# Loading x in two token halves, with statistics per half and the first products on half 0

**Profiler page.** One profiled execution on the slowest core, in us unless ns is written; L12 is line 12 of the kernel. 1 busy time (PEld: TensorE's weight loads), 2 busy tenths in 40 slices (PEclk: granted clock), 3 DMA queues, 4 the chain that ended last, 5 costly groups with the idle time before them and its releaser, 6 DMA issues.

```text
span 1083.7 us, 11257 instructions; the slowest of 8 cores (1050.8 to 1083.7 us)
## 1 busy us (share of the span) xinstructions
PE 1053.5 (97%) x4616; PEld 830.7 (77%) x4616; DVE 545.0 (50%) x673; ACT 318.6 (29%) x391; POOL 188.7 (17%) x93
## 2 busy tenths in 40 slices
PE   3999999999999999999999999999999999999997
PEld 2788888888888888888888888888886535578886
DVE  5863334333343355333442343043763698597886
ACT  4323111012110233011211121266732104267774
POOL 0003112212121203221222122221500420000000
PEclk9888888999999999999999999999999999998887
DMA  9662432134521335315211211112027976889960
GB/s 291 239 213 98 135 117 78 48 110 136 173 83 54 117 117 175 97 39 172 62 59 39 59 39 59 39 59 96 8 77 246 304 254 193 249 275 313 331 230 20
DMA packets 41093, 149.02 MB, mean 138 GB/s; under 512 B 4561, under 2 KB 4689, under 8 KB 41042
## 3 DMA queue, kind: packets, MB, share of 16 engines
q1 hardware_dynamic: 40320, 146.29, 42.7%
q10 hardware_dynamic: 722, 2.01, 0.6%
HBM read 147.76 MB, written 0.52 MB: 137 GB/s over the span
## 4 chain that ended last, share of the span: by engine, by line
PE 95%; DVE 2%; DMA 1%; ACT 1%; SPq 0%; issue 0%; DVEq 0%; ACTq 0%
PE psum L608 45%; PE psum L657 23%; PE psum L564 15%; PE psum L710 8%; DMA x_res<-in_x 1%; PE psum L722 1%; PE psum L782 1%; PE psum L570 1%; DVE w_low L1381 0%; PE psum L738 0%; PE psum L852 0%; PE psum L756 0%; SPq L493 0%; PE psum L757 0%; PE psum L799 0%
## 5 line engine op out<-in xcount | busy, mean ns | idle before, releaser
L522 POOL TENSOR_TENSOR w_low<-raw,w_high 128x1024 fp32r<-128x1024 f32 x62 | 151.7, 2447 | 597.6 <-ACT w_high L1007 597.6
L608 PE MATMUL psum<-h_high,w_high 128*128 128x512 f32 x704 | 223.5, 399 | 2.1 <-ACT h_high L1030 1.3
L608 PE MATMUL psum<-h_high,w_low 128*128 128x512 f32 x704 | 223.0, 399 | 0.0
L608 PE MATMUL psum<-h_low,w_high 128*128 128x512 f32 x704 | 219.8, 399 | 0.0
L1007 ACT ACTIVATE w_high<-raw 128x1024 fp32r<-128x1024 f32 x146 | 153.0, 1055 | 187.5 <-PE psum L657 154.3
L608 PEld LDWEIGHTS psum<-h_high,w_high 128*128 128x128 f32 x704 | 136.6, 194 | 32.5 <-issue 3.6
L608 PEld LDWEIGHTS psum<-h_low,w_high 128*128 128x128 f32 x704 | 136.9, 194 | 28.3
L608 PEld LDWEIGHTS psum<-h_high,w_low 128*128 128x128 f32 x704 | 136.8, 194 | 28.2
L1425 DVE TENSOR_TENSOR fg_plain<-fg_plain,psum 128x1024 f32<-128x1024 f32 x22 | 26.9, 1221 | 257.3 <-PE psum L608 256.9
L1313 DVE CUSTOM_DVE_ANT_0 ada_raw<-ada_raw,cond,cols 128x1024 f32<-128x1024 f32 x72 | 128.2, 1789 | 11.8 <-ACT cond L1013 9.5
L1433 DVE SCALAR_TENSOR_TENSOR x_res<-psum,gate,x_res 128x1024 f32<-128x1024 f32 x48 | 61.6, 1283 | 143.0 <-PE psum L657 142.9
(11 more groups left out here) (270 smaller groups left out, 953.5 us busy)
## 6 DMA issues: line engine op xcount, KB each, us to landing
raw<-in_stream SPq DMA_DIRECT2D x198, 512.0 KB, 6.8
ada_raw<-in_ada SPq DMA_DIRECT2D x72, 512.0 KB, 5.9
x_res<-in_x SPq DMA_DIRECT2D x8, 512.0 KB, 14.3
b_rows<-in_b_rows ACTq DMA_DIRECT2D x1, 512.0 KB, 8.1
c_pad<-in_c_pad ACTq DMA_DIRECT2D x1, 512.0 KB, 5.3
gain_row<-in_gain_row ACTq DMA_DIRECT2D x1, 512.0 KB, 3.5
out<-own_out SPq DMA_DIRECT2D x2, 256.0 KB, 2.2
b_in<-in_b_in ACTq DMA_DIRECT2D x1, 256.0 KB, 4.8
```

The costliest lines, as they stand in the source:

```text
L522: pool.tensor_tensor(low_, raw[RAW[u]][:, :], high.bitcast(F32), ALU.subtract).then_inc(S["w_low_pool"], 1)
L608: last = pe.matmul(bank(to + half), w[:, rows], x[:, k, HALF * half:HALF * half + HALF], start=(k == 0 and part == 0), stop=(k == KD - 1 a ...
```

**Starting point.**

| | us |
|---|---|
| median of 2 runs | 1105.62 (1085.64 to 1125.61) |
| profiled execution | 1085.56 |
| its span on core 3, the slowest | 1083.7 |
| spans of cores 0 and 1 | 1050.8, 1052.1 |
| spans of cores 4 to 7 | 1061.6 to 1062.6 |
| mean granted clock, core 3 / core 0 / core 4 | 0.949 / 0.996 / 0.976 |
| TensorE busy on core 3 | 1053.5 (97%) |
| VectorE, ScalarE, GpSimd busy | 545.0, 318.6, 188.7 |

**Computes.**

```python
mod = silu(c) @ w_ada + b_ada            # shifts sh1.., scales sc1.., gates gt1..
h = rms_norm(x, g_ffn1) * (1 + sc1) + sh1
x = x + 0.5 * gt1 * ((silu(h @ w1_a) * (h @ w3_a)) @ w2_a)
...                                      # token mixer, second feed-forward layer, last norm
def rms_norm(x, g):
    return x * rsqrt(mean(x * x, axis=-1) + EPS) * g
```

**Change tried.** x is loaded in 16 pieces of 512 tokens instead of 8 of 1024: after two tiles of w_ada the 8 pieces of half 0, then weight units 0 and 1 and two tiles of w_ada, then the 8 pieces of half 1, units 2 and 3, and the rest of w_ada. Each half has its own squares, root, reciprocal, diagonal and spread. TensorE sums the squares of half 0 over all 8 tiles with one-column products accumulated in PSUM; of half 1 it takes tiles 0 to 3 singly and 4+5 and 6+7 as pairs added by VectorE. Tiles 0 and 1 of h are scaled and split in halves of 512 tokens; the products of units 0 to 2 on half 0 stand ahead of those on half 1. From tile 2 on, all is in full width, as before. The products of the first layer are the same in number.

```diff
--- before.py
+++ after.py
@@ -139,7 +139,7 @@
 
 RAW, RAW_BEFORE = slots(RAW_FROM, RAW_UNTIL, range(N_UNITS), RAW_FREE)
 SPLIT, SPLIT_BEFORE = slots(SPLIT_FROM, SPLIT_UNTIL, SPLIT_UNITS)
-RAW_COUNT = [sum(RAW[v] == RAW[u] and v not in SHARED for v in range(u + 1)) + (RAW[u] >= len(RAW_FROM) - KD) for u in range(N_UNITS)]
+RAW_COUNT = [sum(RAW[v] == RAW[u] and v not in SHARED for v in range(u + 1)) + (RAW[u] >= len(RAW_FROM) - 2 * KD) for u in range(N_UNITS)]
 
 
 def split_while():
@@ -389,9 +389,9 @@
             for name in names:
                 S[name] = sem(name)
 
-        x_then_raw_loaded = [sem(f"x_then_raw_loaded{m}") for m in range(KD)]
-        x_loaded = x_then_raw_loaded
-        raw_loaded = [sem(f"raw_loaded{n}") for n in range(len(RAW_FROM) - KD)] + x_then_raw_loaded
+        x_then_raw_loaded = [sem(f"x_then_raw_loaded{m}") for m in range(2 * KD)]
+        x_loaded = [x_then_raw_loaded[0:KD], x_then_raw_loaded[KD:2 * KD]]
+        raw_loaded = [sem(f"raw_loaded{n}") for n in range(len(RAW_FROM) - 2 * KD)] + x_then_raw_loaded
         ada_loaded = [sem(f"ada_loaded{n}") for n in range(ADA_EARLY + ADA_RING)]
         named("cols_loaded", "cond_loaded", "b_loaded", "c_loaded", "stored", "consts", "cond_full", "cond_ready",
               "ada_used", "mod_added", "act_step", "dve_step",
@@ -487,16 +487,18 @@
                 n, m = ADA_TILES[p]
                 sp.dma_start(ada_raw[ADA_SLOT[p]][:, :], a["ada"][ADA_ORDER[n], m]).then_inc(ada_loaded[ADA_SLOT[p]], 16)
 
-            for p in range(4):
-                ada(p)
-            for m in range(KD):
-                sp.dma_start(x_res[:, m, :], a["x"][:, m, :]).then_inc(x_loaded[m], 16)
-            for m in range(2):
-                weight(2 * m)
-                weight(2 * m + 1)
-                ada(2 * m + 4)
-                ada(2 * m + 5)
-            for p in range(8, 2 * KD):
+            for half in range(2):
+                t = slice(HALF * half, HALF * half + HALF)
+                if half == 0:
+                    ada(0)
+                    ada(1)
+                for m in range(KD):
+                    sp.dma_start(x_res[:, m, t], a["x"][:, m, t]).then_inc(x_loaded[half][m], 16)
+                weight(2 * half)
+                weight(2 * half + 1)
+                ada(2 * half + 2)
+                ada(2 * half + 3)
+            for p in range(6, 2 * KD):
                 ada(p)
             for u in STREAM[EARLY_UNITS:]:
                 weight(u)
@@ -572,24 +574,31 @@
             pe.wait_ge(S["consts"], 4)
             pe.wait_ge(S["cond_loaded"], 16)
             for half in range(2):
-                last = pe.matmul(bank(4 + half), ones[0:1, :], cond_row[:, HALF * half:HALF * half + HALF], start=True, stop=True)
+                last = pe.matmul(bank(6 + half), ones[0:1, :], cond_row[:, HALF * half:HALF * half + HALF], start=True, stop=True)
             last.then_inc(S["cond_full"], 1)
 
-            pe.wait_ge(S["x_squared"], KD - 2)
-            keep_warm(6, 1)
-            pe.wait_ge(S["x_squared"], KD - 1)
-            keep_warm(7, 1)
-            for half in range(2):
-                pe.wait_ge(S["x_summed"], half + 1)
+            keep_warm(8, 1)
+
+            def square_sums(half, m, first, last_):
+
                 for j in range(4 * half, 4 * half + 4):
-                    last = pe.matmul(bank(0)[:, j:j + 1], square_sum[:, j * P:(j + 1) * P], ones[:, 0:1], start=True, stop=True)
-            last.then_inc(S["stat_full"], 1)
-            keep_warm(6, 1)
-
-            for half in range(2):
+                    last = pe.matmul(bank(5 - half)[:, j:j + 1], h_plain[:, m, j * P:(j + 1) * P], ones[:, 0:1],
+                                     start=first and j == 4 * half, stop=last_ and j == 4 * half + 3)
+                if last_:
+                    last.then_inc(S["stat_full"], 1)
+
+            def spread_rstd(half):
+
                 pe.wait_ge(S["diagonal_ready"], half + 1)
                 pe.matmul(bank(6 + half), ones[:, :], diagonal[:, 4 * half:4 * half + 4, :].rearrange("p j c -> p (j c)"),
                           start=True, stop=True).then_inc(S["rstd_full"], 1)
+
+            for m in range(KD):
+                pe.wait_ge(S["x_squared"], m + 1)
+                square_sums(0, m, m == 0, m == KD - 1)
+            pe.wait_ge(S["cond_ready"], 1)
+            keep_warm(5, 1)
+            spread_rstd(0)
 
             def up(i, gate_, f):
 
@@ -611,29 +620,53 @@
 
             def first_ups():
 
-                pe.wait_ge(S["root_done"], 1)
-                low_done(pe, 0)
-                for half in range(2):
-                    pe.wait_ge(S["h_split"], half + 1)
-                    up_tile(0, 0, 0, 0, range(2), range(half, half + 1))
-                low_done(pe, 1)
-                up_tile(1, 1, 0, 2, range(2))
+                h0, h1 = range(0, 1), range(1, 2)
+                pe.wait_ge(S["h_split"], 1)
+                for u in range(2):
+                    low_done(pe, u)
+                    up_tile(u, u % 2, 0, 2 * u, range(2), h0)
                 pe.wait_ge(S["h_ready"], 1)
                 for u in range(2):
-                    up_tile(u, u % 2, 0, 2 * u, range(2, 3))
+                    up_tile(u, u % 2, 0, 2 * u, range(2, 3), h0)
+                for m in range(4):
+                    pe.wait_ge(S["x_squared"], KD + m + 1)
+                    square_sums(1, m, m == 0, False)
+                for n, m in enumerate((5, 7)):
+                    pe.wait_ge(S["x_summed"], n + 1)
+                    square_sums(1, m, False, m == 7)
+                pe.wait_ge(S["h_split"], 2)
+                pe.wait_ge(S["h_ready"], 2)
+                for u in range(2):
+                    up_tile(u, u % 2, 1, 2 * u, range(3), h0)
+                spread_rstd(1)
+                low_done(pe, 2)
+                pe.wait_ge(S["root_done"], 2)
+                for k in range(2):
+                    up_tile(2, 0, k, 4, range(3), h0)
+                pe.wait_ge(S["h_split"], 3)
+                for u in range(3):
+                    up_tile(u, u % 2, 0, 2 * u, range(2), h1)
+                low_done(pe, 3)
                 pe.wait_ge(S["rstd_ready"], 2)
-                for u in range(2, EARLY_UNITS):
-                    low_done(pe, u)
-                    up_tile(u, u % 2, 0, 2 * u, range(3))
-                for k in range(1, KD - 1):
-                    pe.wait_ge(S["h_split"], k + 2)
+                for k in range(2):
+                    up_tile(3, 1, k, 6, range(3), h0)
+                pe.wait_ge(S["h_ready"], 3)
+                for u in range(3):
+                    up_tile(u, u % 2, 0, 2 * u, range(2, 3), h1)
+                up_tile(3, 1, 0, 6, range(3), h1)
+                pe.wait_ge(S["h_split"], 4)
+                pe.wait_ge(S["h_ready"], 4)
+                for u in range(EARLY_UNITS):
+                    up_tile(u, u % 2, 1, 2 * u, range(3), h1)
+                for k in range(2, KD - 1):
+                    pe.wait_ge(S["h_split"], k + 3)
                     for u in range(EARLY_UNITS):
                         up_tile(u, u % 2, k, 2 * u, range(2))
-                    pe.wait_ge(S["h_ready"], k + 1)
+                    pe.wait_ge(S["h_ready"], k + 3)
                     for u in range(EARLY_UNITS):
                         up_tile(u, u % 2, k, 2 * u, range(2, 3))
-                pe.wait_ge(S["h_split"], KD + 1)
-                pe.wait_ge(S["h_ready"], KD)
+                pe.wait_ge(S["h_split"], KD + 2)
+                pe.wait_ge(S["h_ready"], KD + 2)
                 for u in range(EARLY_UNITS):
                     up_tile(u, u % 2, KD - 1, 2 * u, range(3)).then_inc(S["unit_used"], 1)
 
@@ -1010,31 +1043,53 @@
             act.dma_start(cols[:, :], a["cols"]).then_inc(S["cols_loaded"], 16)
             act.wait_ge(S["consts"], 4)
             act.wait_ge(S["cond_full"], 1)
-            act.activation(cond[:, :], banks(4), ACT.Silu).then_inc(S["cond_ready"], 1)
+            act.activation(cond[:, :], banks(6), ACT.Silu).then_inc(S["cond_ready"], 1)
             act.wait_ge(S["cols_loaded"], 16)
+
+            def squares(half, m):
+
+                t = slice(HALF * half, HALF * half + HALF)
+                act.wait_ge(x_loaded[half][m], 16)
+                act.activation(h_plain[:, m, t], x_res[:, m, t], ACT.Square).then_inc(S["x_squared"], 1)
+
+            def token_roots(half):
+
+                js = slice(4 * half, 4 * half + 4)
+                act.wait_ge(S["stat_full"], half + 1)
+                act.activation(token_rms[:, js], bank(5 - half)[:, js], ACT.Sqrt, bias=eps[:, 0:1], scale=1.0 / D).then_inc(S["root_done"], 1)
+
+            def first_high(n, m, half):
+
+                t = slice(HALF * half, HALF * half + HALF)
+                act.wait_ge(S["x_scaled"], n)
+                act.activation(h_high[:, m, t], h_plain[:, m, t], ACT.Identity,
+                               bias=mod[:, SH[0] * KD + m:SH[0] * KD + m + 1]).then_inc(S["h_split"], 1)
+
```

(117 more changed lines are left out.)

**Outcome.** The edit saved 1.4% of the run time.

| | before | after |
|---|---|---|
| median | 1085.51 us (10 runs) | 1066.19 us (12 runs) |
| lowest | 1072.39 us | 1061.96 us |
| profiled execution | 1085.56 us | 1062.84 us |

The ratio after to before is 0.9862, with a 95% interval of 0.9802 to 0.9921: some 15 us faster.

A forecast was written before the change was run, and what follows sets the result against it. It took the load of x, then TensorE, to bound the kernel where the change acts. One row of products, 6.3 us, gained less 1.2 us given back made about 5 us: 1085.6 - 5 = 1080.6, forecast 1081 us, range 1062 to 1101 us.

The forecast's parts named there:

- cores 2 and 3 not lowered at all, about 1058 us: Clock side case for TensorE: cores 2 and 3 never granted the 0.81 clock, giving about 1058 us in total.
- About 5 us gained: row 2 of the products starts at 43.3 us.: First layer's opening: one row of 24 products, 6.3 us, gained and 1.2 us given back, about 5 us net.
- The rest of the sum for half 1.: After half 1 lands at 27.7 us: VectorE work of some 12 us, row 2 scaling near 42 us, products near 43.3 us.
- First products near 20 us.: Half 0 of x lands by 15.2 us; root, spread and scaling follow; first products near 20 us, only 12 on half 0.
- TensorE starts earlier and stays longer at the lower clock: Strongest way to slower, on all cores: each 100 us more at 0.81 costs some 14 us, total about 1094 us.

**Why the prediction's number held and its reasoning did not.**

**The main cause of the measured gain is TensorE's granted clock, and not work done earlier.** In the profile before, six of eight cores were granted 0.81 of the clock near the end, two of them for 159 us of the beginning as well, and the slowest took 1083.7 us; after the change no core was, and the slowest took 1061.0 us. With that clock taken out the change costs time: the kernel before, in two later executions where no core was lowered, took 1053.23 and 1053.54 us, and the changed kernel, in its seven executions where none was, 1061.96 to 1063.22 us. The profiles say the same: the cores that were never at 0.81 ended at 1050.8 and 1052.1 us before and at 1054.2 to 1061.0 us after. By the ratio some 15 us were gained; as the change costs some 9 us, the clock gave some 24 us.

- *The forecast.* It said 1081 us (1062 to 1101) and no change beyond 2% as the likeliest. The median was 1066.19 us and the ratio 0.9862: inside the range, 15 us under the number, and inside it by luck: the reason given for the gain was wrong in sign, and the clock, which the range allowed for in either direction, more than made up for it. Its side case "cores 2 and 3 not lowered at all, about 1058 us" is close to the 1062.84 us of the profiled execution after, because two errors nearly cancel: it left out the stretch of 105 us at 0.81 near the end, which cost a core some 11 us (1062 against 1051 us), and it took 5 us of gain where core 0 lost 10.2 us.
- *"About 5 us gained: row 2 of the products starts at 43.3 us."* Wrong, and in sign. The products of row 2 (the third tile of x, the first in full width) started at 53.1 to 59.0 us, and the opening of 75.9 us on a full-clock core became one of 82.0 to 87.9 us on the eight cores. The step that failed is the root of half 1 (the root of the mean square per token, made once the second half of x is there): it was put down as following the landing of x with only its diagonal, and the sums of squares on TensorE had no term at all. They stand in TensorE's order between the first products and everything of half 1; they took 10.0 us of core 0's chain there, after 13.5 us for half 0. With VectorE adding the squares instead, row 2 came at 49.7 us.
- *The rest of the sum for half 1.* Off by 6.4 us even without those sums (49.7 against 43.3 us). With VectorE's sums, on the earliest core, the halved additions, the two columns of mod ahead of them and the squares that wait behind on ScalarE brought the scaling of half 1 to 38.2 us; from there to the products of row 2 it was 11.6 us, as on cores 0 and 2 of the changed kernel (47.5 to 59.0 us and 42.0 to 53.5 us). The prediction had allowed 15.6 us for all from 27.7 us, its time for the landing, to these products; it was 22.0 us.
- *"First products near 20 us."* 27.0 us on core 2 and 30.5 us on core 0, for the same cause; with VectorE's sums 22.6 us at the earliest. That they are few was right: 12 products on half 0 stand ahead of half 1's spread, and only the first six of them run before its sums of squares.
- *"TensorE starts earlier and stays longer at the lower clock" as the way to slower.* The first products did come earlier (26.6 to 30.7 us against 34.9 us), but six of them only; the unbroken run of products began at 53 to 59 us instead of 42 us, and no core was at 0.81. A late start does not keep the clock either: with useless products holding all cores of the kernel before back by 12 us, 16 of 20 pairs of cores were lowered and it took 1083.52 us.
- *What governs 0.81.* It comes to pairs of neighbouring cores, and whether a pair escapes depends on how far apart cores stand in the program. With the odd cores of the kernel before held back by 8 to 11 us, 1 pair of 24 was lowered against 25 of 32 without, on the same chip, and it took 1062.68 us, ratio 0.9912. Held back by 4 us (another chip), 14 of 16 were still lowered. What counts seems to be the distance inside the pair: with the four cores of a die held in steps, spread at least as far but with neighbours 1 to 7 us apart where unlowered, 7 of 16 pairs were lowered on that same chip. Why distance helps is not shown.
- *What stays open.* Why the changed kernel escaped in its first runs (5 lowered pairs of 44). Its low-clock opening scatters the cores, but pairs whose spans were less than 1 us apart escaped too, and when it was run again, beside the kernel before on one chip, 7 of its 8 pairs were lowered and its two executions below 1100 us took 1076.33 and 1078.23 us, more than any of the kernel before's 1070.37 to 1075.64 us there. That the clock made the measured gain is shown; that the change brings this about wherever it runs is not, and this second run speaks against it.

The Trainium skill, "TensorE: Matmul & The Clock Gate", section "Seeing it yourself", tells of a peak-current limiter that takes a whole die to 13/16 of the clock once three of its cores run dense products, and holds it as long as the load lasts. The level agrees (0.81). The traces differ in the rest: in the kernel before all eight cores ran dense products from 200 to 880 us at a granted 1.00; the early stretch of cores 2 and 3 ended after 159 us under the same load, and so did a late one of two cores with the odd cores held back by 4 us, some 90 us before the program's end; and 0.81 came to two cores of a die while the other two kept 1.00.

**What to carry to other kernels.**

Where all cores run one TensorE-bound program, compare the spans of cores at full clock before believing a gain of one or two per cent: here the whole gain, and the hiding of a 9 us loss, was the granted clock. Setting neighbouring cores some 10 us apart at the start gave 0.9% on one chip. Before moving additions from an idle VectorE to TensorE, count the one-column products at the low clock's price and look for what stands behind them in TensorE's order.

**What the runs showed of the hardware.**

- A one-column fp32 product with 128x128 weights is two records of 0.21 us at the low clock (128 in 27.46 us). TensorE was busy without a gap with them from 11.1 to 24.8 us on core 0 of the changed kernel, and the products behind, at 30.5 us, still ran at the 1.2 GHz level.
- In the traces a stretch at 0.81 begins in both cores of a pair within 0.3 us of their own time (917.3 and 917.1, 969.6 and 969.8 us with all cores held back), also where one of the two was held back by 34 products (965.8 and 966.0 us). It began at 39 to 48, 824, 847, 906 to 926 or 952 to 974 us. Those that ended well before the program did lasted 158 to 161 us (the two that began at 824 and 847 us with some 7 us at half clock inside). These two ended some 90 us before the program did, and of the first of them the trace shows TensorE busy without a gap at a granted 1.00 behind it, from 985 to 1060 us.
- Chips differ: the kernel before had 12 of 28, 25 of 32, 36 of 48 and 24 of 24 pairs lowered on four of them.
